# Hybrid decoder layer on eight cores: a first stream in six blocks, a division behind the barrier, states as a diagonal, and a last output half in quarters

## The diff under test

- The first stream comes in six blocks, of 1, 1, 1, 1, 2 and 2 row groups; the third and the fourth lie where the third lay. The weights `sq`, which take that place, wait for the fourth.
- The second memory tile gets a PSUM bank of its own (bank 6), its product no longer waits for the first division, and its division is VectorE's first instruction behind the barrier.
- `state_product` makes each head by itself: 64 key columns by 128 value columns, the two heads of a pair in turn within each step, into their own rows and columns of PSUM.
- The states stand in `diagonal`, for each pair 128 rows by 256 columns, head 0 in the upper left and head 1 in the lower right, zeros elsewhere; POOL clears it once `la_sum`, whose memory it takes, is no longer needed, and VectorE's copies wait for that. `attend` makes one product of 128 rows and 256 columns for each pair and then adds the two heads' own; `o_even` is gone. `update_state` works on half the rows at a time, four instructions instead of two.
- The output's pieces are five: two halves of the first tile, one half and two quarters of the second, each in a bank; the transposes go to the banks of `attend`'s results. Statistics are taken by 256 columns. The last tile is finished and stored as one half and two quarters.

```diff
-    CHUNKS = [(0, 1), (1, 2), (2, 4), (4, 6), (6, 8)]
+    CHUNKS = [(0, 1), (1, 2), (2, 3), (3, 4), (4, 6), (6, 8)]
...
-        mo_ps = bank[:, 1, :].rearrange("p (s c) -> p s c", s=TILES)
+        mo_ps = bank[:, 1, 0:HW], late_ps
...
             def take_memory(s):
                 dve.wait_ge(exp_done, s + 1)
                 nc.vector.reciprocal(inverse[:, s, :], total[:, s, :]).then_inc(inv_done, 1)
-                dve.wait_ge(inv_done, s + 1)
-                dve.wait_ge(mo_ready, s + 1)
-                nc.vector.tensor_tensor(mem_out[:, s, :].rearrange("p (h d) -> p h d", d=DH),
-                                        mo_ps[:, s, :].rearrange("p (h d) -> p h d", d=DH),
-                                        inverse[:, s, :].rearrange("p (h a) -> p h a", a=1).to_broadcast([P, MEM_H, DH]),
-                                        ALU.mult).then_inc(mo_read, 1)
+                if s == 0:
+                    dve.wait_ge(inv_done, 1)
+                    dve.wait_ge(mo_ready, 1)
+                    scale_memory(nc, mem_out, mo_ps[0], inverse, 0)
...
-                pe.wait_ge(*((mo_read, s) if s else (natural, 1)))
+                if s == 0:
+                    pe.wait_ge(natural, 1)
...
+        diagonal = at("diagonal", [P, TILES, PAIRS, 2, DV], 45 * KB)
...
+        PIECES = [(0, 0, 512, 2), (0, 512, 1024, 3), (1, 0, 512, 4), (1, 512, 768, 5), (1, 768, 1024, 1)]
+        o_bank, st_ps, turned_bank = (bank[:, 0, :], bank[:, 6, :]), bank[:, 7, 0:PAIRS * DV], (0, 6)
...
+            pool.wait_ge(sum_rounded, NPRE - 2)
+            pool.wait_ge(sum_split, NPRE - 2)
+            nc.gpsimd.memset(diagonal[:, :, :, :, :], 0.0).then_inc(wide_cleared, 1)
             pool.wait_ge(scaled, 1)
...
-            for half in range(2):
-                act.wait_ge(final, half + 1)
-                act.dma_start(out[1, :, HALVES[half]], y[:, 1, HALVES[half]]).then_inc(out_stored, 16)
-            act.wait_ge(out_stored, 48)
+            for n, cols in enumerate(LAST_COLUMNS):
+                act.wait_ge(final, n + 1)
+                act.dma_start(out[1, :, cols], y[:, 1, cols]).then_inc(out_stored, 16)
+            act.wait_ge(out_stored, 16 * (1 + len(LAST_COLUMNS)))
...
-                for a in range(PAIRS):
-                    last = nc.vector.scalar_tensor_tensor(state[:, 1, a, :], state[:, 0, a, :], end_decay[:, a:a + 1],
-                                                          st_ps[:, a * DV:(a + 1) * DV], ALU.mult, ALU.add)
+                for half in range(2):
+                    rows = slice(half * DK, (half + 1) * DK)
+                    for a in range(PAIRS):
+                        last = nc.vector.scalar_tensor_tensor(diagonal[rows, 1, a, half, :], diagonal[rows, 0, a, half, :],
+                                                              end_decay[rows, a:a + 1], st_ps[rows, a * DV:(a + 1) * DV],
+                                                              ALU.mult, ALU.add)
...
+            def residual(n):
+                s, first, end, at = PIECES[n]
+                dve.wait_ge(y_ready, n + 1)
+                nc.vector.scalar_tensor_tensor(y[:, s, first:end], x_own[:, s, first:end], ALPHA, bank[:, at, 0:end - first],
+                                               ALU.mult, ALU.add).then_inc(y_read, 1)
+                dve.wait_ge(y_read, n + 1)
+                for quarter_ in range(first // 256, end // 256):
+                    nc.vector.bn_stats(stats[:, s, quarter_, :], y[:, s, quarter_ * 256:(quarter_ + 1) * 256]).then_inc(stats_done, 1)
...
+            scale_memory(nc, mem_out, late_ps, inverse, 1)
             weights(0)
...
             dve.wait_ge(s_ready, 1)
+            dve.wait_ge(wide_cleared, 1)
...
-                nc.vector.tensor_copy(state[rows, 0, :, :], s_ps[rows, :, half * DV:(half + 1) * DV]).then_inc(s_done, 1)
+                nc.vector.tensor_copy(diagonal[rows, 0, :, half, :], s_ps[rows, :, half * DV:(half + 1) * DV]).then_inc(s_done, 1)
...
-                        last = nc.tensor.matmul(s_ps[:, a, :], mt_sb[:, k, rows], wv_raw[a][:, k * 2 * DV:(k + 1) * 2 * DV],
-                                                start=(k == 0), stop=(k == KC - 1))
+                        for half in range(2):
+
+                            last = nc.tensor.matmul(
+                                s_ps[half * DK:(half + 1) * DK, a, half * DV:(half + 1) * DV],
+                                mt_sb[:, k, a * P + half * DK:a * P + (half + 1) * DK],
+                                wv_raw[a][:, (2 * k + half) * DV:(2 * k + half + 1) * DV], start=(k == 0), stop=(k == KC - 1))
...
-                for h in (0, 2, 1, 3):
-                    rows, a = head_rows(h), h // 2
-                    if h == 1:
-                        pe.wait_ge(o_even, s + 1)
-                    nc.tensor.matmul(o_bank[s][:, h * DV:(h + 1) * DV], qs[rows, s, a * P:(a + 1) * P],
-                                     state[rows, s, a, :], start=True, stop=False)
-                    last = nc.tensor.matmul(o_bank[s][:, h * DV:(h + 1) * DV], att[:, s, h, :], gv[:, s, h * DV:(h + 1) * DV],
-                                            start=False, stop=True)
-                    if h == 2:
-                        last.then_inc(o_even, 1)
+                for a in range(PAIRS):
+                    nc.tensor.matmul(o_bank[s][:, 2 * a * DV:2 * (a + 1) * DV], qs[:, s, a * P:(a + 1) * P],
+                                     diagonal[:, s, a].rearrange("p h d -> p (h d)"), start=True, stop=False, skip_group_check=True)
+                    for h in (2 * a, 2 * a + 1):
+                        last = nc.tensor.matmul(o_bank[s][:, h * DV:(h + 1) * DV], att[:, s, h, :], gv[:, s, h * DV:(h + 1) * DV],
+                                                start=False, stop=True, skip_group_check=True)
...
+            for piece in range(3):
+                project(piece, AHEAD[0])
             state_product()
             add_to_state()
+            project(3, AHEAD[0])
             attend(0)
+            project(4, AHEAD[0])
+            project(0, AHEAD[1])
+            project(1, AHEAD[1])
             attend(1)
+            for piece in range(2, 5):
+                project(piece, AHEAD[1])
             turn_mixed(0)
```

More of the change, by code:

```diff
@@ L99, in project_own @@
         fac_late = sb("fac_late", [P, NF, W])
-        top, total, inverse = (sb(n, [P, TILES, MEM_H]) for n in ("top", "total", "inverse"))
+        top, total = (sb(n, [P, TILES, MEM_H]) for n in ("top", "total"))
         spare = k_all[:, :, :, :].rearrange("p n i c -> p (n i c)")
@@ L623, in memory_output @@
                 pe.wait_ge(*unit_taken("vm"))
-                pe.wait_ge(*((mo_read, s) if s else (natural, 1)))
+                if s == 0:
+                    pe.wait_ge(natural, 1)
                 for j in range(MEM_H * MB):
                     h, b = j // MB, j % MB
-                    last = nc.tensor.matmul(mo_ps[:, s, h * DH:(h + 1) * DH], probsT[:, j, :], vm[:, b, h * DH:(h + 1) * DH],
+                    last = nc.tensor.matmul(mo_ps[s][:, h * DH:(h + 1) * DH], probsT[:, j, :], vm[:, b, h * DH:(h + 1) * DH],
                                             start=(b == 0), stop=(b == MB - 1))
@@ L772, in small_at @@
                 size *= n
-            small[0] += 128
-            return at(name, shape, 50 * KB + small[0] - 128)
+            small[0] += 256
+            return at(name, shape, 50 * KB + small[0] - 256)
         nw, square_sum, rms = small_at("nw", [P, 1]), small_at("square_sum", [P, TILES, GLA_H]), small_at("rms", [P, TILES, GLA_H])
         newton, eps = small_at("newton", [P, 2, TILES, 2 * GLA_H]), small_at("eps", [P, 2])
-        stats, mean_var, rstd = small_at("stats", [P, TILES, 2, 6]), small_at("mean_var", [P, TILES, 2]), small_at("rstd", [P, TILES])
+        stats, mean_var, rstd = small_at("stats", [P, TILES, 4, 6]), small_at("mean_var", [P, TILES, 2]), small_at("rstd", [P, TILES])
         loads = [*((w_raw[:, k:k + 2], ins["w_out"][:, k:k + 2]) for k in (4, 6)), (x_own[:, :, :], ins["x_own"]),
@@ L1550, in _ @@
             lower_part(1)
-            residual(0, 0)
-            residual(0, 1)
+            residual(0)
+            residual(1)
             weight(0)
-            residual(1, 0)
-            residual(1, 1)
+            residual(2)
+            residual(3)
+            residual(4)
             weight(1)
-            for half in range(2):
-                nc.vector.scalar_tensor_tensor(y[:, 1, HALVES[half]], y[:, 1, HALVES[half]], rstd[:, 1:2], ln_c[:, HALVES[half]],
-                                               ALU.mult, ALU.add).then_inc(final, 1)
+            for cols in LAST_COLUMNS:
+                nc.vector.scalar_tensor_tensor(y[:, 1, cols], y[:, 1, cols], rstd[:, 1:2], ln_c[:, cols], ALU.mult, ALU.add
+                                               ).then_inc(final, 1)
         @block.tensor
@@ L1747, in state_product @@
                 for a in range(PAIRS):
```

(13 more changed lines are left out.)

63 lines of the change are left out of this document (23 added, 40 removed).

## What the kernel has to compute

```python
proj = x @ w_in
log_a = log_sigmoid(ga @ w_a2 + b_a) / 16
o_gla = gla(gq, gk, gv, log_a)        # S_t = diag(a_t) S_{t-1} + k_t^T v_t ;  o_t = q_t S_t ; 4 heads, dk 64, dv 128
o_gla = o_gla * rsqrt(mean(o_gla ** 2) + 1e-6) * gla_nw          # per head
o_sb  = stick_breaking(sq, sk, sv)    # strictly causal, A = beta * prod(1 - beta) over the keys between ; 4 heads of 64
o_mem = softmax(mq @ km.T / 8) @ vm   # 256 memory tokens, 4 heads of 64 ; km, vm = mem @ w_mem_kv
mix = concat(o_gla * silu(gg), o_sb * silu(sg), o_mem * silu(mg))
y = mix @ w_out
out = layer_norm(2 ** 0.25 * x + y) * ln_g + ln_b
```

## Where the time went without the edit

| | |
|---|---|
| timed runs | 381.73, 382.40, 383.94 us; median 382.4 |
| the profiled execution | 386.13 us |
| its span on the slowest core (core 3) | 384.2 us; the others 377.9 to 382.9 |
| TensorE busy on that core | 366.9 us, 95% of the span, 2816 matmuls |
| VectorE, ScalarE, POOL busy | 282.3, 209.2, 63.2 us (73%, 54%, 16%) |
| mean granted TensorE clock | 0.954 on core 3, 0.954 to 0.991 over the cores |
| loads | 40.13 MB read, 1.05 MB written, 107 GB/s over the span |

### Its profile

One profiled execution on the slowest core, in us unless ns is written; L12 is line 12 of the kernel. 1 busy time (PEld: TensorE's weight loads), 2 busy tenths in 40 slices (PEclk: granted clock), 3 DMA queues, 4 the chain that ended last, 5 costly groups with the idle time before them and its releaser, 6 DMA issues.

```text
span 384.2 us, 7019 instructions; the slowest of 8 cores (377.9 to 384.2 us)
## 1 busy us (share of the span) xinstructions
PE 366.9 (95%) x2816; PEld 355.3 (92%) x2816; DVE 282.3 (73%) x498; ACT 209.2 (54%) x390; POOL 63.2 (16%) x66
## 2 busy tenths in 40 slices
PE   2899999999999999999999999999999999999992
PEld 2899999989999999999999999999999999986881
DVE  2678799876878766785866859798978788833455
ACT  3565877754556444445536355277689796811311
POOL 8601000013000000000000006246622331000002
PEclk9988889999999999999999999999999889997896
DMA  7978333321030210303003033306593989300002
GB/s 195 322 258 229 109 113 109 111 63 60 3 111 0 61 50 2 111 0 108 5 3 107 3 109 108 112 9 207 167 291 117 281 269 299 119 0 2 0 0 109
DMA packets 6961, 41.61 MB, mean 108 GB/s; under 512 B 1025, under 2 KB 1298, under 8 KB 2578
## 3 DMA queue, kind: packets, MB, share of 16 engines
q1 hardware_dynamic: 6162, 40.03, 33.7%
q10 hardware_dynamic: 768, 1.15, 0.8%
HBM read 40.13 MB, written 1.05 MB: 107 GB/s over the span
## 4 chain that ended last, share of the span: by engine, by line
PE 70%; DVE 5%; ACT 1%; issue 1%; DVEq 0%
PE bank L1611 36%; PE bank L1729 10%; PE bank L1794 6%; PE bank L1645 3%; PE bank L1634 3%; PE bank L1625 2%; PE bank L1626 2%; PE bank L1752 2%; PE bank L1713 2%; PE bank L1774 1%; PE bank L1772 1%; DVE x_lo L1487 1%; DVE prod L1303 1%; ACT wk_hi L1054 0%; DVE keep L1362 0%
## 5 line engine op out<-in xcount | busy, mean ns | idle before, releaser
L1611 PE MATMUL bank<-wvka_hi,x_hi 128*128 128x272 f32 (+1 forms) x224 | 65.2, 291 | 0.0
L1611 PE MATMUL bank<-wvka_hi,x_lo 128*128 128x272 f32 (+1 forms) x224 | 63.9, 285 | 0.0
L1611 PE MATMUL bank<-wvka_lo,x_hi 128*128 128x272 f32 (+1 forms) x224 | 63.8, 285 | 0.0
L1323 DVE TENSOR_TENSOR wT_lo<-bank,wT_hi 128x512 fp32r<-128x512 f32 (+1 forms) x32 | 21.5, 673 | 32.3 <-ACT wT_hi L1046 32.1
L1015 ACT ACTIVATE keep<-bank 128x512 f32<-128x512 f32 x28 | 16.8, 599 | 50.7 <-PE bank L1626 50.7
L1611 PEld LDWEIGHTS bank<-wvka_hi,x_hi 128*128 128x128 f32 x224 | 42.3, 189 | 0.0
L1611 PEld LDWEIGHTS bank<-wvka_hi,x_lo 128*128 128x128 f32 x224 | 42.3, 189 | 0.0
L1611 PEld LDWEIGHTS bank<-wvka_lo,x_hi 128*128 128x128 f32 x224 | 42.3, 189 | 0.0
L1307 DVE TENSOR_TENSOR_SCAN prod<-keep,carry 128x256 f32<-128x256 f32 x56 | 38.8, 734 | 0.0
L1046 ACT ACTIVATE wT_hi<-bank 128x512 fp32r<-128x512 f32 (+1 forms) x32 | 18.7, 585 | 34.7 <-PE bank L1634 34.5
L1611 PE MATMUL bank<-x_hi,wk_hi 128*128 128x256 f32 x128 | 36.8, 287 | 0.0
(11 more groups left out here) (316 smaller groups left out, 1140.8 us busy)
## 6 DMA issues: line engine op xcount, KB each, us to landing
x_raw<-in_xT SPq DMA_DIRECT2D x7, 1024.0 KB, 6.1
x_raw<-in_x_pre SPq DMA_DIRECT2D x7, 1024.0 KB, 6.9
x_raw<-in_w_gate SPq DMA_DIRECT2D x4, 1024.0 KB, 5.6
wo_raw<-in_w_out SPq DMA_DIRECT2D x4, 1024.0 KB, 9.9
x_raw<-in_w_gv SPq DMA_DIRECT2D x3, 1024.0 KB, 6.1
x_raw<-in_w_own SPq DMA_DIRECT2D x2, 1024.0 KB, 12.3
x_raw<-in_w_mem SPq DMA_DIRECT2D x2, 1024.0 KB, 7.1
gate<-in_w_own SPq DMA_DIRECT2D x1, 1024.0 KB, 16.0
```

The lines of the kernel that those rows point to most:

```text
L1323: nc.vector.tensor_tensor(lo, turned, hi.bitcast(F32), ALU.subtract).then_inc(wt_done, 1)
L1611: last = nc.tensor.matmul(out, a, b, start=start, stop=stop)
```

## A guess before measuring

TensorE's own work and its few gaps were taken as the bound until VectorE and the last store; 0 - 0.4 - 6.5 (TensorE: -3.6 - 3.1 + 0.2) - 0.8 = -7.7, from 382.4 to 374.7 us, range 372.8 to 378.8.

## Measured

Run time went down by 2.3%.

The changed kernel takes 373.55 us, the median of four runs (373.4 to 373.6), against 382.36 for the kernel before (381.73 to 383.94): a ratio of 0.9766, with an interval of 0.9744 to 0.9788. That is 8.8 us, 1.1 more than the 7.7 forecast. Times here and in the experiments leave out five executions in which the cores of one die ran behind the other's at a lower granted clock; three of them took 400 to 408 us. The profiled execution took 373.53, its slowest core (core 1) 371.8, the others 369.0 to 371.2. The mean granted clock was 0.993 to 0.996 on all cores, where the profiled execution of before had 0.954 to 0.991.

The account below looks back on a forecast made before the run.

Parts of the forecast that it names:

- stream: First stream in six blocks: TensorE's 1.0 us gap shrinks, but it then waits for `gq`; value 0, bounds -1.0 and +0.5.
- barrier: Second memory division moved behind the barrier: TensorE arrives last and starts again sooner; -0.4 us, bounds 0 and -0.5.
- state product: `state_product` by heads, 64 instructions with array halves in turn: 3.4 us against 7.03, gain 3.6.
- attend: Diagonal states, fewer products and shape changes: 1.73 us a call, 2.13 at clock 0.81, against 3.85; gain 3.1 for two calls.
- quarters, TensorE and tail: Last output half in quarters: TensorE +0.2 us; tail -0.8, from 0.55 in residual and statistics and 0.25 in final step and stores.
- Rival 1: In `state_product` the array halves run one after the other, 7.0 us, nothing won there: 378.3 us in all; chance 0.12.
- Rival 4: In `state_product` weight loads come out of hiding: +9.1 to +12 us, 383.8 to 386.7 in all; chance 0.07.
- rival 2: The 128-column products of `attend` keep 0.24 us an instruction: 376.1 us in all; chance 0.08.
- rival 3: The clock falls to half (1.2 GHz) in the faster stage, costing 1.3 us: 376.0 us in all; chance 0.09.
- the margin of 0.1: Before `attend`: VectorE copies states for 0.88 us while TensorE has 1.05 us of other work, so TensorE should not wait.
- the first quarter's pair hides beside the second's products: In the tail: VectorE's residual and statistics for the first quarter (0.9 us) run during TensorE's second-quarter products (1.4 us).
- the slope between 512 and 256 KB: Last store's landing: 2.8 us for 512 KB, 2.1 for 256 KB, so 128 KB was expected to land in 1.75.

Follow-up runs that it names:

- third group: Four runs on one shared chip, about the key loop and the quarters; there the changed kernel took 375.64 us against 385.07 for the kernel before.
- second group: Four runs on one shared chip, about state product and attend; the kernel before took 382.67 us, the changed kernel was not run but reckoned at 373.7.
- halves in turn: Changed kernel with the same 64 state-product instructions, all of one column half and then all of the other: 376.46 us, 0.9839 of the kernel before.
- diagonal undone: Changed kernel with attend by heads again, products of 64 and 128 rows in turn and the wait between row halves: 379.18 us, 0.9901 of the kernel before.
- gate split last: Changed kernel with rounding and splitting of the gated second half moved two steps later, behind the key loop's last step: 374.76 us against 375.64.
- the halves behind it: As gate split last, plus the last output half in one piece, two final pieces and stores, and four tiny VectorE instructions: 374.23 us, 0.9724 of the kernel before.

## Afterwards

### Why the prediction came close, and where it missed

| step | forecast | measured |
|---|---|---|
| stream | 0 | -0.5 at the barrier, 0.0 in the time |
| barrier | -0.4 | -0.5 in the gap, -0.2 in the time |
| state product | -3.6 | -3.5 in the stage, -3.3 with its two ends, -3.8 in the time |
| attend | -3.1 | -3.1 in the stages, -5.5 in the time |
| quarters, TensorE and tail | +0.2 - 0.8 | +0.6 - 0.2 in the stages of the third group, +0.5 in the time |
| sum | -7.7 | -8.8 |

The last column's times, -0.2 - 3.8 - 5.5 + 0.5, make -9.0. That this is near -8.8 says little: the two large terms rest on the reckoned 373.7, the runs behind -5.5 lie 3.5 to 6.4 above it, and the ranges behind the two small ones overlap.

**Stream.** The mechanism was right: the first gap shrank (to 0.6, it did not go), and `gq` and the unit behind it became the next waits. That they take back the whole gain does not show in the medians at full clock: about 0.5 us was left at the barrier, though the ranges overlap, and a gain that passes on beyond `gq` is one of the signs of being wrong that the prediction named. That any of it reaches the end is not shown.

**Barrier.** As forecast on TensorE, 0.5 on every core. That it would reach the end was not argued: TensorE was taken to be the bound up to 335 us, but in the key loop it waits for VectorE on some cores, before as after the change; in the changed kernel this makes that loop, on cores 1, 3, 5 and 6, 49.6 to 49.8 us long where core 0 takes 48.7.

**State product.** Right: 64 instructions in 3.54 us, 0.11 a pair. Rival 1, the halves one after the other, is what the order of halves in turn makes true, in part. Rival 4 did not come: both halves use all rows, and 64 loads and products took 3.54 us. The rule that stood beside it, from the Trainium skill's "TensorE: Matmul & The Clock Gate", Part 3, "The mechanism" (a load overlaps running matmuls only if its row group differs), is thus not borne out by this trace. The same section of the Trainium skill has matmuls start in program order; here L1777 at 338.49 started ahead of L1768 at 338.81, which stands before it.

**Attend.** The stages came out at 1.78 and 1.67 against 1.73 forecast, and rival 2's price is gone. Two errors made the gain look right: the 3.85 of before was a reading at 0.81 (at full clock 3.29), and the 2.13 expected after assumed that this clock stays. The part that failed is the clock: the prediction had the fall to half as a danger of the new stage (rival 3), while it was the old `attend` that brought it about on one or two cores in most runs, and the slowest core sets the time. That is the 2.4 us between stage and time in diagonal undone. In the kernel before it was less: in the second group its slowest core stood 0 to 2.3 us, 1.1 in the median, above the slowest of its cores at 0.992 or more. One condition named for a failure was met in small: TensorE waited for the copied states, since the margin of 0.1 was none.

```profile
  DVE diagonal L1553: 0.2, 1
```

(What the first product of `attend`, L1788, waited for: us, times.) With the fourth piece 512 columns wide this wait is gone and the first `attend` takes 1.67.

**Quarters.** This step failed in sign: forecast -0.6, measured +0.4 in the stages (30.99 and 7.71 in gate split last, which has the quarters, 30.39 and 7.91 in the halves behind it) and +0.5 in median times whose ranges overlap. On TensorE 48 instructions of 256 columns for 24 of 512 were priced at 0.2; they cost 0.3 by the starts in the trace (48 x 0.120 against 24 x 0.227), and 0.1 more through the wait just shown. Another 0.1 is moved, not lost: the table ends this stage where the last product starts, and a last product of 256 columns is 0.11 shorter, so the tail seems shorter by as much. The last 0.1 I cannot place. In the tail the 0.55 for residual and statistics came (0.56: from the last residual's start to the aggregation 1.45 before, 0.89 after), but "the first quarter's pair hides beside the second's products" did not: VectorE finishes the first tile until 362.5, is late for everything behind it, and gives back 0.27. The final step and the stores lost 0.1 (4.04 us from the final step's start to the end, 3.96 before) where 0.25 was to be won: the slope between 512 and 256 KB did not go on, 2.1 to 2.0.

**The sum.** At full clock the stages of the table make 7.1 us: 0.5 at the barrier, 6.2 from the first output product to the last, 0.3 in the tail. The cores at 0.992 or more say about the same: 377.9 us in the median in the kernel before (second group), 370.4 in the changed kernel (result), 7.5 apart, though on two chips. That leaves 1.3 to 1.7 of the 8.8; about 1.1 is what the slowest core of the kernel before lost to its clock, the rest I cannot place. This is reckoned, not shown by a run. So the sum left out about 1.1 us of clock and took about 1.0 too much for the quarters; that the two misses have opposite signs, and the sum came near, is luck. What stays open: how much of the half microsecond at the barrier, and of the stream's, arrives at the end, and why the clock falls on one core and not on another.

### What to carry to other kernels

Put small products that use half the columns in turn, and do not mix row shapes: here alternating halves halved a stage, and each change of shape cost 0.2 us. A shorter piece at the end pays only if the engine behind it is idle when the piece arrives; look at its start, not at its duration. On eight cores look at every core's clock in every run, since a stage that slows one core now and then slows the kernel.

### What the runs showed of the hardware

- The two column halves of TensorE take their instructions separately: four or so of one half run ahead of earlier ones of the other (338.49 against 338.81).
- Behind a stretch of 16 short products with changes of shape the clock went to half for 3.4 us on single cores, with TensorE hardly idle (7.44 of 7.50 us busy); behind the 12 products of one row shape it did so on none of 80 traced cores.
- An 8 KB instruction load among the packets of the last store came with a tail 0.9 us longer (8.85 against 7.91); in a kernel with one split moved the load lay 8 us before the end and the tail was short again.
